# Slot-weight products inside the first gate unit, and two mixer units grouped by feature tile

**Profile.** How to read it: one execution, slowest core, us unless ns; L and a number is a source line. 1 busy time by engine, 2 the same in 40 slices (tenths; PEclk the granted TensorE clock), 3 DMA queues, 4 the chain that set the end, 5 groups by cost and what they waited for, 6 DMA issues and landing times.

```text
span 766.2 us, 12172 instructions
## 1 busy us (share of the span) xinstructions
PE 747.7 (98%) x4755; PEld 656.7 (86%) x4755; DVE 667.9 (87%) x917; ACT 515.5 (67%) x650; POOL 95.5 (12%) x119
## 2 busy tenths in 40 slices
PE   8999999999999999999999999999999999999994
PEld 5999999877777799999999978888888888888873
DVE  5699999888888887999979687988999899998897
ACT  6434446786868774335694465788888888888863
POOL 1100001224333400000020001011111111110000
PEclk9999999999999999999999999999999999999997
DMA  8945446698889954455458475899999999999972
GB/s 347 365 144 191 172 166 247 218 329 306 289 298 331 369 204 167 166 185 201 165 201 306 196 277 205 335 368 370 370 368 362 360 381 376 359 369 345 369 270 79
DMA packets 39030, 213.12 MB, mean 278 GB/s; under 512 B 7275, under 2 KB 7531, under 8 KB 19100
## 3 DMA queue, kind: packets, MB, share of 16 engines
q1 hardware_dynamic: 23268, 165.39, 58.3%
q0 software_dynamic: 15264, 45.55, 16.6%
q10 hardware_dynamic: 432, 1.31, 0.5%
HBM read 192.92 MB, written 31.65 MB: 293 GB/s over the span
## 4 chain that ended last, share of the span: by engine, by line
PE 58%; DVE 19%; DMA 13%; ACT 4%; issue 3%; POOL 1%; SPq 0%; DVEq 0%; ACTq 0%; POOLq 0%
PE bank L2018 34%; PE bank L1711 10%; DVE conv L1180 6%; DVE w_lo L1125 5%; PE bank L1714 5%; DMA out_ret_sample<-S_ring 5%; DMA out_ret_sample<-S_five 3%; DMA out_ret_sample<-xT 3%; DMA raw<-weights 3%; PE bank L2008 2%; ACT w_hi L776 1%; DMA xT<-in_state_ret 1%; PE bank L2050 1%; PE bank L1959 1%; DVE rot L1229 1%
## 5 line engine op out<-in xcount | busy, mean ns | idle before, releaser
L1130 DVE TENSOR_TENSOR ring_lo<-raw,ring_hi 128x2048 fp32r<-128x2048 f32 x72 | 163.5, 2288 | 22.5 <-ACT ring_hi L783 22.5
L1711 PE MATMUL bank<-h_hi,w_hi 128*128 128x264 f32 (+1 forms) x632 | 164.4, 292 | 0.3 <-ACT oT L941 0.3
L1711 PE MATMUL bank<-h_lo,w_hi 128*128 128x264 f32 (+1 forms) x632 | 161.4, 288 | 0.0
L1125 DVE TENSOR_TENSOR w_lo<-raw,w_hi 128x1024 fp32r<-128x1024 f32 x112 | 136.6, 1220 | 26.9 <-ACT w_hi L776 26.5
L776 ACT ACTIVATE w_hi<-raw 128x1024 fp32r<-128x1024 f32 x112 | 117.9, 1052 | 55.4 <-PE bank L1714 51.0
L783 ACT ACTIVATE ring_hi<-raw 128x2048 fp32r<-128x2048 f32 x72 | 138.2, 1919 | 20.0 <-PE bank L2018 19.1
L1711 PEld LDWEIGHTS bank<-h_hi,w_hi 128*128 128x128 f32 x632 | 119.1, 188 | 2.2 <-issue 1.5
L1711 PEld LDWEIGHTS bank<-h_lo,w_hi 128*128 128x128 f32 x632 | 119.1, 188 | 0.6
L1180 DVE SCALAR_TENSOR_TENSOR conv<-u,vec,conv 128x256 f32<-128x256 f32 x240 | 101.7, 477 | 0.6
L1714 PE MATMUL bank<-h_hi,w_lo 128*128 128x264 f32 (+1 forms) x632 | 92.3, 289 | 0.2 <-DVE w_lo L1125 0.2
L1714 PEld LDWEIGHTS bank<-h_hi,w_lo 128*128 128x128 f32 x632 | 84.5, 188 | 0.4 <-DVE w_lo L1125 0.4
(11 more groups left out here) (325 smaller groups left out, 1418.8 us busy)
## 6 DMA issues: line engine op xcount, KB each, us to landing
raw<-weights SPq DMA_DIRECT2D x152, 1024.0 KB, 7.0
S_ring<-in_state_ret POOLq DMA_DIRECT2D x20, 512.0 KB, 7.1
out_ret_sample<-S_ring POOLq DMA_DIRECT2D x20, 512.0 KB, 6.7
xT<-in_state_ret POOLq DMA_DIRECT2D x8, 512.0 KB, 6.9
out_ret_sample<-xT POOLq DMA_DIRECT2D x8, 512.0 KB, 7.3
S_five<-in_state_ret POOLq DMA_DIRECT2D x4, 512.0 KB, 5.4
out_ret_sample<-S_five POOLq DMA_DIRECT2D x4, 512.0 KB, 10.1
out_ret_prompt<-S_out POOLq DMA_DIRECT2D x8, 256.0 KB, 6.6
```

Source lines behind the costliest of these rows:

```text
L1125: dve.tensor_tensor(part_view(w_lo, w), raw_view(w), part_view(w_hi, w).bitcast(f32), ALU.subtract).then_inc(lo_ready, 1)
L1130: dve.tensor_tensor(ring_view(ring_lo, k), raw[raw_slot(NCM + k)][:, :].rearrange("p (k n) -> p k n", k=4), ring_view(ring_hi, k).bitcast( ...
L1711: pe.matmul(out, hi[:, k, cols], b[:, k0 + k, :], start=first and k == 0 and j == 0, stop=False)
```

**Starting point.**

- median of 3 runs: 767.28 us (767.08 to 767.32)
- profiled execution: 767.98 us, its span 766.2 us
- TensorE matmul (PE) busy: 747.7 us, 98%
- VectorE (DVE) busy: 667.9 us, 87%
- ScalarE (ACT) busy: 515.5 us, 67%
- DMA traffic: 213.12 MB, mean 278 GB/s

**Computes.**

```python
out = (g_a * y_a + g_b * y_b) @ w_o               # y_a = silu(norm(conv)) @ w_conv_out
x = x + out
t = rmsnorm(x)                                    # then the mixture of 16 experts
comb = p_g * sum(w * one_hot(eid, 16))            # two experts per token, weight w
hg, hu = t @ w_gate_e[e], t @ w_up_e[e]
y = (silu(hg) * hu * comb) @ w_down_e[e]
```

**Change tried.** It does two things, both in the TensorE program.

In `passes`, the first `cout` unit and the first `wo` unit wait for their low weights at the start, and make the three products of a feature tile together, tile by tile. In all other units nothing changes.

In `experts_pe`, the bank of the slot weights is opened where it was, but in the first round the six matmuls of `weigh` are issued between the two halves of the first expert's gate product. In later rounds (which this input doesn't need, by the data) they stay in front.

```diff
@@ passes
                 hi, lo = part_view(w_hi, w), part_view(w_lo, w)
                 cols = slice(0, 128) if m is None else slice(m * 128, (m + 1) * 128)
+                if w in (FIRST["cout"], FIRST["wo"]):
+                    pe.wait_ge(lo_ready, w + 1)
+                    for k in range(ks):
+                        pe.wait_ge(clo_ready if w == FIRST["cout"] else mlo_ready, k + 1)
+                        for j, (a, b) in enumerate(((hi, x_hi), (hi, x_lo), (lo, x_hi))):
+                            ins = pe.matmul(out, a[:, k, cols], b[:, k, :], start=k == 0 and j == 0, stop=k == ks - 1 and j == 2)
+                    return ins
                 for k in range(ks):
-                    if w == FIRST["cout"]:
-                        pe.wait_ge(clo_ready, k + 1)
-                    if w == FIRST["wo"]:
-                        pe.wait_ge(mlo_ready, k + 1)
                     for j, b in enumerate((x_hi, x_lo)):
@@ weigh
-            def weigh(rd):
+            def weigh(rd, b):
 
                 pe.wait_ge(vw_ready, 1)
-                b = opened(("ws", rd))
@@ experts_pe
-                weigh(rd)
+                slots = opened(("ws", rd))
                 if rd:
+                    weigh(rd, slots)
                     to_features(0, rd)
```

**Effect.** The kernel needs nearly the same time, 0.5% more.

| | before | after |
|---|---|---|
| median of 6 runs each, taken together | 767.09 us (766.65 to 767.32) | 770.96 us (769.62 to 772.13) |
| profiled execution | 767.98 us | 770.83 us |
| its span | 766.2 us | 769.0 us |

The change is slower: ratio 1.005, 95% interval 1.004 to 1.006, or +3.9 us between the medians. Between the two profiled executions it is +2.85 us; the forecast was +2.6. That these two differences aren't the same has a reason, which the experiments bring out.

The account below looks back on a forecast made before the run. TensorE, busy 98% of the span, was taken as the bound. Slot weights +1.2 (the `wo` gain of 0.86 already used, `cout` zero) and clock +1.4 gave +2.6 us: 769.9 us, range 768.0 to 771.9.

Parts of the forecast that it names:

- Sign and mechanism: First expert's gate unit: slower by 2.6 us, as moved slot weights delay `Q`, TensorE waits and its clock falls.
- The `cout` grouping at zero: First `cout` unit: next unit starts 0.74 us sooner, at most 0.83, but the first `wo` unit waits for tile 7 anyway.
- The `wo` grouping at 0.86: First `wo` unit: three matmuls left after the last tile, so 0.86 us gained and carried whole; bounds 0.4 and 0.9.
- The slot weights at +1.2: First gate unit: copy and `Q` 1.90 us later, TensorE stands 3.7 us; 1.2 us lost with the 0.86 already used.
- The clock at +1.4: Behind the new hole in the gate unit: clock falls to half, costing 0 to 1.6 us, perhaps twice; 1.4 taken.
- The base: Whole run: profiled execution 767.98 us, median 767.28; the 0.70 difference was put on the median forecast.
- The stall alone: Rival, gate unit: TensorE waits for `Q`, but the clock doesn't fall or falls inside the hole; +1.2, 768.5 us; chance 0.20.
- Faster: Rival, gate unit: `Q` there by 469.4, so the 0.86 and 1.6 us from full clock count; 764.8 us; chance 0.04.
- The grouping doesn't carry: Rival, before the experts: the 0.86 us is lost again behind VectorE before 463; 770.8 us; chance 0.08.
- The clock falls twice: Rival, gate unit: half clock also in the first half, delaying `Q`; 770.8 us, with the second fall 772.4; chance 0.12.

Follow-up runs that it names:

- e3_q_early: The whole change, but VectorE makes `Q` ahead of its copy of the slot weights: 765.21 us, ratio to before 0.9973.
- e1_group_only: Against the changed kernel, slot weights back in front of the gate unit, so only the `cout` and `wo` groupings remain: 765.98 us, ratio to before 0.9985.
- e4_hole_filled: The whole change plus four float32 matmuls of 512 columns, results unread, ahead of the transposes that wait for `Q`: 768.09 us, ratio to before 1.0017.
- e9_change_again: The changed kernel itself, unaltered, timed again beside the kernel before: 769.93 us, ratio to before 1.0045.
- e11_change_look: The changed kernel itself, unaltered, profiled once more: 769.50 us.
- e10_change_look: The changed kernel itself, unaltered, profiled once more: 770.78 us.
- e7_cout_only: Against the kernel before, only the first `cout` unit grouped, slot weights in front: 766.74 us, ratio to before 0.9998.
- e8_wo_only: Against the kernel before, only the first `wo` unit grouped, slot weights in front: 766.25 us, ratio to before 0.9994.
- e12_q_early_only: The kernel before with one edit, VectorE makes `Q` ahead of its copy of the slot weights: 766.0 us, ratio to before 0.9992.
- e6_q_early_weigh_front: Against the changed kernel, `Q` made ahead of the slot-weight copy and slot weights back in front of the gate unit: 765.09 us, ratio to before 0.9987.

**Why the prediction was right.**

**Sign and mechanism** held. Nothing in the experts makes up the delay (from the first transposes of the second expert's features to the end it is 281.5 us in both profiles), and the new wait for `Q` is what costs: with it taken away the whole change is faster than before (`e3_q_early`).

**The `cout` grouping at zero.** Its arithmetic held (0.81 us out of the unit; 0.74 to 0.83 forecast), and so did its cover in the profiled pair: `m_lo` came only 0.17 us sooner. But the cover was that execution's late load. Where the load was in time, `cout` alone gave 0.21 us and the two groupings together 1.06. That the sum of 0 and 0.86 comes near this is luck in part: I gave the whole gain to `wo`, and `wo` alone gave 0.45. It is one gain, most of which is made only by both.

**The `wo` grouping at 0.86.** Measured 0.87 from `m_lo` to the next unit. From the start of the `cout` unit the profiled pair shows 0.66, because the load took 0.19 us longer. It carried: with both grouped, the kernel is 0.0015 faster (`e1_group_only`), which is 1.1 us, or 0.8 between the medians.

**The slot weights at +1.2.** The copy was expected at 466.8 and came at 466.65. `Q` was expected at 472.1 and came at 471.98, and the wait was expected at 3.7 us and was 3.52. TensorE came to the transposes 1.12 us later. Against the profiled execution this term was right. (463.38 in the reckoning is 463.35 in the earlier trace rows, which changes nothing.) It leaned on 0.68 us of slack, though, that a full clock takes away. With the clock up the transposes of `Q` come at 10.00 us in the first stretch with the slot weights in front and at 12.75 with them moved: 2.75 us, the full length of the twelve long matmuls (12 x 0.2275 = 2.73), with nothing hidden. What the prediction counted as two effects, a wait hidden by slack and a fall that costs 1.6, is in part one: at half clock TensorE is later and waits less.

**The clock at +1.4: mis-sized.** The fall came where it was put, behind the hole. One half-clock stretch cost 1.5 to 1.7 us (second stretches of 14.42 to 14.54 against 12.88 with the hole filled), not 1.4, and a double one 2.6, above what I took, though inside "perhaps twice". From the medians, each against its own before, the changed kernel less `e4_hole_filled` is 3.4 - 1.3 = 2.1 us, between the two. The distance from +2.6 to the medians' +3.4 and +3.9 comes from this term and from the lost slack. With the usual executions of both kernels, full clock before and one half-clock stretch after, the rows give (12.75 - 10.00) + (14.50 - 12.88) - 1.06 = 3.3 us. The rest goes by how long the clock is down. The nearness of the profiled pair's +2.85 to +2.6 is partly luck: the profiles of `e9_change_again` and `e11_change_look`, with one such stretch as well, have spans of 767.8 and 767.7 us, only 1.6 and 1.5 above that of before. The 1.2 and 1.3 us between them and the first profile lie nearly all before the gate unit, 0.83 of it in the late weight load (28.41 against 27.58 and 27.57 us).

The changed kernel's first six runs spread over 2.5 us, the eleven of `e4_hole_filled` over 1.3. The clock over the whole run goes with this. Of all thirteen runs of the changed kernel, profiled ones included, the eight at 0.992 to 0.994 have spans of 767.7 to 769.0 us and the five at 0.990 or 0.991 of 769.0 to 770.3. The double stretch of `e10_change_look` belongs to a run at 0.990. That the other four had one too is inferred, since only profiled executions show the stretches.

**The base.** I put 0.70 us, the difference between profile and median, on the median and left it unexplained. The profiled execution of before had the fall in the gate unit, a late weight load (29.07 us against 28.62 without one) and a `cout` unit that started at 393.36, where the other thirteen profiles have 392.62 to 393.26; `e7_cout_only` and `e8_wo_only`, whose slot weights are in the same place, had no fall. Against a before without that fall the changed kernel loses 0.6 us more (10.00 against 10.62). The kernel before ran 79 times beside the experiments. Of these, 54 had a clock of 0.995 to 0.997 over the whole run and a median of 766.56 us, and 22 had at most 0.993, as the profiled one, and a median of 767.08: 0.5 us apart, about those 0.6. So its usual execution is probably the one without the fall, though no second profile of before shows it. `e12_q_early_only` supports it: there the seven runs at 0.995 or more have a median of 765.44 us and the four at 0.993 one of 767.12, 1.7 us apart. A fall costs its full price where nothing waits for `Q`, and a third of it where the wait takes up the rest.

**The rivals.** "The stall alone" was built as `e4_hole_filled`: forecast 1.2 over before, measured 1.3. "Faster" needed `Q` by 469.4 and was forecast at 764.8; `e3_q_early` supplies that and takes 765.21. Its stretch shows where the gain comes from: 9.06 against 10.62 us, not because the clock no longer falls (that alone gives 0.6), but because then nothing waits. "The grouping doesn't carry" fell with `e1_group_only`. "The clock falls twice" did not occur in any profile: the clock was up in the first half of the gate unit in all eight with the slot weights moved.

**What to carry to other kernels.**

When an instruction is moved behind long work, follow its consumer: on an engine that works in order, everything behind that consumer moves too, and the one that somebody waits for may have nothing to do with it. `Q` needed no slot weights. The cure is to put it ahead of the wait, not to choose another place for the slot weights.

A hole in TensorE's work can be paid twice, by the wait and by the clock behind it. The one of 3.5 us was, in all five profiles that have it unfilled; those of 0.8 and 1.3 us weren't in the three profiles that have them. Price both, and test them apart by filling the hole. And slack read from one execution is slack under that execution's clock and its DMA times: reckon it again with the full clock before something is moved into it.

**What the runs showed of the hardware.**

- The half-clock stretch behind the same hole of 3.52 us came in two lengths in four profiles of one kernel, 3.4 us (three times) and twice that (once). In the latter it began while TensorE still stood.
- The granted clock also fell with no idle gap in front, behind small matmuls, in the profiled executions of before and `e1_group_only`, but not in those of `e7_cout_only`, `e8_wo_only`, `e6_q_early_weigh_front` and `e12_q_early_only`, which have the same small matmuls in the same place. It goes by the execution and not by the kernel: each of these six kernels has runs with a whole-run clock of 0.995 or more and runs with 0.993 or less.
- Eight transposes of 128 columns take 1.09 us at full clock and 1.97 at half, six of them 1.06 to 1.11 and 1.71.
